# The 64 sample tokens leave the dense expert products, and the split of the weight pieces is divided between two engines

## The edit

The dense products lose the 64 sample tokens: width TD = 512 instead of 576. The gate matrices, one-hot units and hidden tiles are made for 512 tokens (TB = 32 tokens a gate block, 16 blocks; EARLY = 10, so 40 kept tiles and nine kept groups). The sample tokens' 64 x 128 experts are fetched as rows: 64 gathers of 128 rows of u, then 64 of v, each 128 x 2048 numbers (two experts for each of 64 tokens). VectorE multiplies a gathered u row by the token's x, held in `aux`, and sums it (`dot`); after Gelu and weight it adds weighted v rows in `aux` (`row_sum`). TensorE transposes x before and the sums after (`turned_rows`). In groups from the second piece pair on (`P_ROUND`) ScalarE makes `wh`, GpSimd only `wl`. PSUM is used by bank, results of v rotate over four banks, and `added`, `gated` and `low` work on PSUM directly. The steady loop is written out.

```diff
-TB = 48
-NTB = T // TB
+TD = 512
+TB = 32
+NTB = TD // TB
-EARLY = 8
+EARLY = 10
-QUERY_ORDER = ("q q s q q s" + " q q p s" * 6 + " p" * 5 + " t" + " p" * 5).split()
+QUERY_ORDER = ("q q s q q s" + " q q p s" * 6 + " p" * 6 + " t" + " p" * 8).split()
+SP_N = H * TOPK // SP_COPIES          # 64
+ROWS = 2
+STEADY = 8 * (EARLY - 1)
+DOT_AT = [s + 5 for s in range(SP_N)]
+SUM_AT = [STEADY + 16 * (s // G2) + 2 * (s % G2) + 1 for s in range(SP_N)]
+STEP_AT = DOT_AT + SUM_AT
+GATHER_AT = [1, 3] + [a + 3 for a in STEP_AT[:-ROWS]]
...
@@ SyncE: reload of a kept hidden tile
             if g or k >= 2:
-                sp.wait_ge(S["m_done"], G2 * g + k - 1)
+                sp.wait_ge(S["m_lo"], G2 * g + k - 1)
...
@@ GpSimd
-        on(P_F // 2 + 3, N_PIECES // 2)
+        def gather(s):
+            r_ = s % ROWS
+            if s == 0:
+                pool.wait_ge(S["picks_ready"], 2 * SP_COPIES)
+                pool.wait_ge(S["turned"], 1)
+            elif s < ROWS:
+                for u in range(2):
+                    pool.wait_ge(S[f"hid_kept{u}"], 16 * KEPT // 2)
+            else:
+                pool.wait_ge(S["row_done"], s - ROWS + 1)
+            j = s % SP_N
+            pool.indirect_dma_start(out=rows[r_][:, :], out_offset=None, in_=u_in if s < SP_N else v_in,
+                                    in_offset=bass.IndirectOffsetOnAxis(ap=expert[:, j:j + 1], axis=0)
+                                    ).then_inc(S[f"row_in{r_}"], 16)
+        on(P_F // 2 + 3, HPV)
+        for p in range(2 * HPV, N_PIECES):
+            for s, slot_ in enumerate(GATHER_AT):
+                if slot_ == p - 2 * HPV:
+                    gather(s)
+            i, u = divmod(p, 2)
+            if p < P_ROUND:
+                split(i, u, wh, wl, p - 1)
+            else:
+                pool.wait_ge(S["hi_done"], p + 1)
+                pool.tensor_tensor(wl[u][:, :, :], wr[u][:, :, :], wh[u][:, :, :].bitcast(F32),
+                                   ALU.subtract).then_inc(S["lo_done"], 1)
...
@@ ScalarE
+        def high(n, source):
+            act.wait_ge(S["m_done"], n + 1)
+            act.activation(yp[:, n % (2 * G2), 0:TD], source, ACT.Copy).then_inc(S["m_hi"], 1)
+        def event(slot_):
+            p = 2 * HPV + slot_ + 2
+            if P_ROUND <= p < N_PIECES:
+                if p == P_ROUND:
+                    act.wait_ge(S["lo_done"], P_ROUND)
+                act.wait_ge(S[f"raw_full{p % 2}"], 16 * (p // 2) + 16)
+                act.wait_ge(S["piece_used"], p - 1)
+                act.activation(wh[p % 2][:, :, :], wr[p % 2][:, :, :], ACT.Copy).then_inc(S["hi_done"], 1)
...
         for g in range(EARLY - 1):
             for d in range(KD // 2):
                 if d % 2 == 0:
                     k = d // 2
-                    act.wait_ge(S["m_done"], G2 * (g + 1) + k + 1)
-                    act.activation(p_high(yp, G2 * ((g + 1) % 2) + k), halves(mm[k % 2][:, :]), ACT.Copy
-                                   ).then_inc(S["m_hi"], 1)
+                    high(G2 * (g + 1) + k, gl[k % 2][:, :])
+                event(8 * g + d)
+        for g in range(EARLY, NG):
+            hp, at_ = HPS + 8 * (g - EARLY), STEADY + 16 * (g - EARLY)
+            for k in range(G2):
+                event(at_ + 2 * k)
+                act.wait_ge(S["piece_used"], 2 * (hp + k) + 2)
+                act.activation(bank(k % 2, k // 2), bank(k % 2, k // 2), ACT.Gelu).then_inc(S["gelu_done"], 1)
+                event(at_ + 2 * k + 1)
+                high(G2 * g + k, bank(k % 2, k // 2))
+            for d in range(KD // 2):
+                event(at_ + 8 + d)
...
@@ VectorE
+        def added(d, x):
+            j = 2 * d + x
+            dve.tensor_tensor(mg[:, j, 0:TD], mg[:, j, 0:TD], bank(x, d % 2), ALU.add
+                              ).then_inc(S[f"evacuated{x}"], 1)
+        def dot(s):
+            r_ = s % ROWS
+            if s == 0:
+                wait("turned", 1)
+            wait(f"row_in{r_}", 16 * (s // ROWS + 1))
+            dve.scalar_tensor_tensor(rows[r_][:, :], rows[r_][:, :], 1.0, wide_aux, ALU.mult, ALU.mult,
+                                     accum_out=hid[:, s:s + 1]).then_inc(S["row_done"], 1)
+        for g in range(EARLY - 1):
+            def after(d):
+                if d % 2 == 0:
+                    kept_gated(g + 1, d // 2)
+                sparse(8 * g + d)
+            collect(HPV + 4 * g, g, lambda d: kept_low(g + 1, d // 2) if d % 2 else None, after)
...
@@ TensorE
-        def joined(p):
+        def dense(p, low_at, half=0):
             def passes(k):
-                yield wh, 0, p[:, k, 0:PH], 0, 0
-                yield wl, 0, p[:, k, 0:HT], 1, 1
-                yield wh, 1, p[:, k, PH:2 * PH], 0, 0
-                yield wh, 1, p[:, k, 2 * PH:2 * T], 1, 0
-                yield wl, 1, p[:, k, PH:PH + HT], 1, 1
+                yield wh, half, p[:, k, 0:TD], 0, 0
+                yield wh, half, p[:, k, low_at:low_at + TD], 1, 0
+                yield wl, half, p[:, k, 0:TD], 1, 1
```

More of the change, by code:

```diff
@@ L239, in trunk_program @@
     gsum = r.take("gsum", [128, NBL * H])
[L240 to L252, removed]
+    spare = at["CV"] + 4 * CONST["upper"][0]
+    r = Region(spare, at["CV"] + 4 * CONST["iota16"][0])
+    expert = r.take("expert", [128, SP_N], U32)
+    weight = r.take("weight", [128, SP_N])
+    hid = r.take("hid", [128, SP_N])
     ps = [nc.alloc_psum_tensor(f"ps{i}", [128, 2, 512], F32) for i in range(2)]
@@ L282, in both, with bank, by_token_block @@
         return ps[slot][:, :, 0:HT]
[L284 to L299, removed]
+    def bank(slot, half):
+        return ps[slot][:, half, 0:TD]
+    def by_token_block(t):
+        return t.rearrange("p (a t) -> p a t", t=TB)
     def heads(t, n=C):
@@ L958, in gmats @@
                         act.wait_ge(S["piece_used"], 2 * hp + 2)
-                        act.activation(halves(gl[b][:, :]), both(b), ACT.Gelu).then_inc(S[f"evacuated{b}"], 1)
+                        act.activation(gl[b][:, :], bank(b, 0), ACT.Gelu).then_inc(S[f"evacuated{b}"], 1)
         weigh(0, 0, 0)
@@ L1519, in _ @@
                           ALU.mult).then_inc(S["pick_done"], 1)
+        wait("pick_done", 1)
+        for c in range(SP_COPIES):
+            own = slice(c * SP_W, (c + 1) * SP_W)
+            mine = lambda t: t[own, SP_BLOCK, :, c:TOPK:SP_COPIES]
+            dve.scalar_tensor_tensor(heads(expert[own, :], TOPK // SP_COPIES), mine(pick[0]), float(NK),
+                                     mine(pick[1]), ALU.mult, ALU.add).then_inc(S["picks_ready"], 1)
+            dve.tensor_copy(heads(weight[own, :], TOPK // SP_COPIES), mine(gate)).then_inc(S["picks_ready"], 1)
+        wait("picks_ready", 2 * SP_COPIES)
         wait("pickT_done", 1)
@@ L1583, in added, with low, collect @@
+        def low(g, k):
+            n = G2 * g + k
+            wait("m_hi", n + 1)
+            dve.tensor_tensor(yp[:, n % (2 * G2), TD:2 * TD], bank(k % 2, k // 2),
+                              yp[:, n % (2 * G2), 0:TD].bitcast(F32), ALU.subtract
+                              ).then_inc(S[f"evacuated{k % 2}"], 1)
+        def added(d, x):
+            j = 2 * d + x
+            dve.tensor_tensor(mg[:, j, 0:TD], mg[:, j, 0:TD], bank(x, d % 2), ALU.add
                               ).then_inc(S[f"evacuated{x}"], 1)
[L1585 removed]
+        def collect(hp, g, between=lambda d: None, after=lambda d: None):
@@ new lines, in _ @@
+        for g in range(EARLY - 1, NG - 1):
+            at_ = STEADY + 16 * (g + 1 - EARLY)
+            for k in range(G2):
+                sparse(at_ + 2 * k)
+                gated(g + 1, k)
+                sparse(at_ + 2 * k + 1)
+                if k < G2 - 1:
+                    low(g + 1, k)
+            collect(HPS + 8 * (g + 1 - EARLY) + G2, g, lambda d: low(g + 1, G2 - 1) if d == 0 else None,
+                    lambda d: sparse(at_ + 8 + d))
+        wait("sums_added", SP_COPIES)
@@ new lines, in turned_rows, with event @@
+        def turned_rows():
+            for k in range(KD):
+                last = pe.transpose(wide_aux[:, 128 * k:128 * k + 128], rows[0][:, 128 * k:128 * k + 128],
+                                    const("ident"))
+            return last
+        def event(slot_):
+            if slot_ == SUMS_TURNED_AT:
+                pe.wait_ge(S["staged"], 2)
+                turned_rows().then_inc(S["turned"], 1)
+        for k in range(COVER):
+            product(HPU + k, 0, k % 2, EV_U[k % 2] + k // 2, dense(xp, T, k // 2), 2)
+            if k == 2:
+                pe.wait_ge(S["staged"], 1)
+                pe.wait_ge(S["gmat_out"], TD // 4)
+                turned_rows().then_inc(S["turned"], 1)
@@ L2051, in _ @@
-        values(HPS + 8 * (NG - EARLY), NG - 1, 1, [e - KD // 2 for e in EV_END])
+            hp, at_ = HPS + 8 * (g + 1 - EARLY), STEADY + 16 * (g + 1 - EARLY)
+            for k in range(G2):
+                product(hp + k, 0, k % 2, base[k % 2] + k // 2 - 1, dense(xp, T, k // 2), 2)
```

(4 more changed lines are left out.)

331 lines of the change are left out of this document (171 added, 160 removed).

## What the kernel has to compute

```python
q = (x @ w_q).reshape(n, 8, 2, 128)
s = einsum('nhpd,hpkd->nhpk', q, sub_keys)          # 8 heads, 2 halves, 128 keys
top_s, top_i = top_k(s, 16)
...                                                  # the best 16 of 16 x 16 pairs
idx = take_along_axis(cand_i, pos);  gate = softmax(best_s)
hid = gelu(einsum('td,thkd->thk', x, u_tab[idx]))    # u_tab, v_tab: 16384 x 2048
out = einsum('thk,thkd->td', hid * gate, v_tab[idx])
```

## Baseline

| | |
|---|---|
| time, median of 3 runs | 5441.86 us (5441.51 to 5442.24) |
| profiled execution: span from first to last instruction | 5440.2 us |
| the profiled execution's own time | only this span is shown for it |
| TensorE / VectorE / ScalarE / GpSimd busy | 5346.2 / 2340.7 / 784.0 / 2790.0 us |
| mean granted TensorE clock | 0.996 |
| DMA | 571.51 MB, mean 105 GB/s |
| end of search, one-hot stage, end of TensorE's pieces | about 2179, 2244 to 2543, about 5415 us |

### One profiled run, no edit

The page is one execution under the profiler, slowest core; times in us unless marked ns, Lnnn a source line. Parts: engine busy times, 40 slices in busy tenths (PEclk is TensorE's granted clock), DMA queues, the critical chain, the costliest instruction groups (busy, mean ns, idle before and its releaser), DMA issues.

```text
span 5440.2 us, 97170 instructions
## 1 busy us (share of the span) xinstructions
PE 5346.2 (98%) x38870; PEld 5236.9 (96%) x38870; DVE 2340.7 (43%) x3887; ACT 784.0 (14%) x1693; POOL 2790.0 (51%) x1576
## 2 busy tenths in 40 slices
PE   7999999999999899999999999999999999999998
PEld 6999999999999899999999999999999999999997
DVE  7833342223421698486554333333333333333334
ACT  5520000111100100486000000000000000000001
POOL 4554444444555456433555555555555555555554
PEclk9999999999999999999999999999999999999999
DMA  3332222223343222356333222222222222222222
GB/s 111 99 112 77 76 81 82 95 95 119 120 160 105 82 84 94 130 165 211 139 129 111 100 93 95 99 95 93 101 95 99 94 94 100 94 91 102 94 91 93
DMA packets 232911, 571.51 MB, mean 105 GB/s; under 512 B 53904, under 2 KB 103312, under 8 KB 227472
## 3 DMA queue, kind: packets, MB, share of 16 engines
q1 hardware_dynamic: 232592, 566.54, 30.6%
HBM read 492.19 MB, written 74.28 MB: 104 GB/s over the span
## 4 chain that ended last, share of the span: by engine, by line
PE 97%; DVE 2%; issue 0%; ACT 0%; DMA 0%; POOL 0%; SPq 0%; DVEq 0%; ACTq 0%; POOLq 0%
PE ps L1685 90%; PE aux L2008 2%; PE aux L1841 2%; PE ps L1718 0%; PE aux L1969 0%; DVE nt L1058 0%; PE aux L1749 0%; PE aux L1909 0%; DVE rst L1076 0%; DVE oa L1526 0%; DVE mg L1058 0%; DVE xl L1064 0%; PE aux L1911 0%; DMA mg<-in_x 0%; PE aux L1935 0%
## 5 line engine op out<-in xcount | busy, mean ns | idle before, releaser
L627 POOL CAST wh<-wr 128x1024 fp32r<-128x1024 f32 x782 | 834.1, 1067 | 2536.5 <-PE ps L1685 1434.0
L629 POOL TENSOR_TENSOR wl<-wr,wh 128x1024 fp32r<-128x1024 f32 x782 | 1942.4, 2484 | 62.6
L1685 PE MATMUL ps<-xp,wh 128*128 128x288 f32 (+1 forms) x7552 | 1811.3, 323 | 0.0
L1685 PE MATMUL ps<-yp,wh 128*128 128x432 f32 (+1 forms) x6144 | 1611.7, 336 | 0.0
L1685 PE MATMUL ps<-xp,wl 128*128 128x288 f32 x4544 | 1327.7, 292 | 0.0
L1685 PEld LDWEIGHTS ps<-xp,wh 128*128 128x128 f32 x7552 | 1241.5, 188 | 18.9
L1685 PE MATMUL ps<-yp,wl 128*128 128x288 f32 x4096 | 1206.0, 294 | 0.0
L1685 PEld LDWEIGHTS ps<-yp,wh 128*128 128x128 f32 x6144 | 1040.6, 188 | 21.0
L1685 PE MATMUL ps<-xh,wh 128*128 128x288 f32 x3296 | 991.3, 301 | 1.6 <-DVE yt L1355 1.6
L1685 PE MATMUL ps<-xl,wh 128*128 128x288 f32 x3296 | 972.3, 295 | 0.0
L1685 PE MATMUL ps<-xh,wl 128*128 128x288 f32 x3296 | 968.9, 294 | 0.0
(11 more groups left out here) (269 smaller groups left out, 3802.0 us busy)
## 6 DMA issues: line engine op xcount, KB each, us to landing
wr<-in_w SPq DMA_DIRECT2D x786, 512.0 KB, 3.3
gates_s<-gbuf SPq DMA_DIRECT2D x12, 3072.0 KB, 11.9
gtile<-gates_s SPq DMA_DIRECT2D x32, 1152.0 KB, 6.3
gl<-hid_s SPq DMA_DIRECT2D x32, 288.0 KB, 3.7
hid_s<-gl SPq DMA_DIRECT2D x28, 288.0 KB, 4.5
qkv<-qkv_s SPq DMA_DIRECT2D x9, 768.0 KB, 5.6
mg<-in_x SPq DMA_DIRECT2D x4, 1152.0 KB, 12.6
qkv_s<-lo SPq DMA_DIRECT2D x16, 288.0 KB, 2.9
```

The lines of the kernel that those rows point to most:

```text
L627: pool.tensor_copy(high[u][:, :, :], wr[u][:, :, :]).then_inc(S["hi_done"], 1)
L629: pool.tensor_tensor(low[u][:, :, :], wr[u][:, :, :], high[u][:, :, :].bitcast(F32), ALU.subtract).then_inc(S["lo_done"], 1)
L1685: mm_ = pe.matmul(two(out) if len(moving.shape) == 3 else out, weights[w][:, t, :], moving, start=first and t == tiles_[0] and not more, s ...
```

## Measured

Faster: a run takes 6.4% less time than it did.

The changed kernel takes 5093.52 us in the median (5086.4 to 5097.98, four runs), against 5442.05 for the kernel before on the same chip: a ratio of 0.9358, with a 95% interval of 0.9345 to 0.9372. That is 348.5 us faster, inside the range of 4980 to 5100, and 65.5 us above the forecast of 5028. The profiled execution of it, 5086.4 us, is the shortest of the four; what is read from its trace is therefore some 7 us kinder than the median.

The account below looks back on a forecast made before the run. TensorE, 98% busy, mostly on weight products, was taken as the bound. Gains 442 + 16 - 4 = 454 us less 40 of kept-group waits gave 414, so 5028 us; own range 5003 to 5060, 8-in-10 range 4980 to 5100.

Parts of the forecast that it names:

- rival (b): Gathers land in 10 to 12 us beside two other streams, adding 32 to 96 us: 5060 to 5125; chance 0.15.
- The width: Dense products on TensorE: 4096 tiles at 0.680 us with 512-wide matmuls, 2785 us against 3227, gaining 442 us.
- Bound (c): Dense products: all matmul cost goes with columns, 0.699 us a tile, 5106 us in total; chance 0.04.
- The one-hot products: One-hot stage: 128 units instead of 144 at 1.01 us, gaining 16 us; a unit every 2.37 us.
- The weight path: Making weight halves: ScalarE 1.06 us, GpSimd 2.40, 3.6 with handovers, under TensorE's 5.44 a piece; no wait in steady groups.
- The kept groups: Nine groups with hidden values back from HBM: TensorE waits 3.5 to 6.5 us each, taken as 4.4, costing 40 us.
- The gathers themselves: 128 gathers: 1 us issue on GpSimd, 6.3 us landing, traffic 337 GB/s against 429 seen; costed at nothing.
- VectorE's hold on the gathers: Shared port on GpSimd's gather issues: at the page's 3.1 us an issue, 128 would cost some 13 us in all.
- The fixed cost of a matmul: TensorE matmuls: some 13 ns independent of width, from rows at 288 and 432 columns, against the page's 2.5 ns.
- Rival (a): Nothing waits in the kept groups: 4988 us; chance 0.13.
- (d): Dense products: the page's matmul rule holds at 512 columns, 0.648 us a tile, 131 us less, 4897; chance 0.02.
- (e): GpSimd builds gather descriptors so slowly that it sets the weight path's pace: slower than before, about 5500; chance 0.03.

Follow-up runs that it names:

- run 8: Changed kernel with ScalarE rounding before it copies and the first two hidden tiles of each next kept group loaded two pieces earlier: 5022.3 us.
- run 10: Kernel of run 8 with the gated hidden values beginning 128 bytes later in SBUF: 4982.39 us, 0.9157 of the kernel before.
- Run 2: Changed kernel with GpSimd making both halves of every weight piece and ScalarE out of the weight path: 5057.75 us.
- run 4: Changed kernel without 62 of the 64 gathers of the kept groups: 5042.36 us.
- run 5: Changed kernel with the first two hidden tiles of the next kept group loaded two pieces earlier: 5033.0 us.
- run 1: Changed kernel with ScalarE rounding the piece after next before it copies the gated hidden tile: 5038.63 us.
- runs 9: Changed kernel, v products of 21 steady groups reading activations at different row and low-half distances; output not the reference's: v tiles 0.680 to 0.700 us.
- 12: Changed kernel with weight tiles 128 bytes later against the moving operands (gated hidden values moved by 256, activations not): 5096.5 us.
- 11: Changed kernel with everything in SBUF 128 bytes later, weights and moving operands alike: 5091.33 us.

## Review

### Why the prediction was right in direction, and 65 us short

The measured 5093.5 us lie in the range of 4980 to 5100, with 6.5 us to spare, but outside the forecast's own range of 5003 to 5060. The wider range was stretched upwards for rival (b), gathers that land too late for VectorE, and that is not what cost the time. That the number is inside it is in part luck. One of the prediction's own signs of being wrong came true: the steady groups take 88.3 us, not 87.0. Step by step:

- *The width.* The line through 288 and 432 columns gave 0.680 a tile, and u tiles take 0.680 to the last digit. For v it failed. The step that was wrong is "4096 x 0.680": half of the tiles have an operand that begins otherwise than the weights, and cost 0.700. 2048 x 0.020 = 41 us, and the chip gives 39.9 (runs 8 and 10). In the kernel before, a tile costs 0.787 us in u and in v alike, so its trace could not warn of it. Bound (c) of the same term, 0.699, happens to be v's value, but not for its reason: u refutes the rule behind it.
- *The one-hot products.* Better than forecast. 64 units lie between two `wl` starts, 2265.02 and 2411.37: 2.29 us for two tiles and a unit, against 2.37. 128 units x 0.08 = 10 us. Why a unit is cheaper is open.
- *The weight path.* Right in the steady groups: 1.06 and 2.40 us, no wait. Run 2 shows that who rounds does not matter there.
- *The kept groups.* Mechanism and place right, size too small: 40 us forecast, 71 measured (changed kernel less run 8, in the medians). In the profiled execution, which is 7 us shorter than the median, 466.8 us less 9 x 64 x 0.700 are 63.6: 42.8 of waits, about 14 of tiles at the 1.2 GHz level (eight times about three, 0.58 each), the rest in gaps of some tenths of a us. The undersized term is the landing of the hidden tile. I took 3.5 to 7.2 us from a trace without gathers and costed their traffic at nothing. With them it is 8.7, and taking them out gives 51 us (run 4), taking the lateness out by an earlier load 60.5 (run 5). The level of the clock behind a long wait was not in the sum. The 0.35 us at every second piece came out as 0.15.
- *The gathers themselves.* The issue was taken as 1 us and is 0.95, and it costs nothing directly. Landing was taken as 6.3 and is 8.3 in the median of the kept stretch, 7.9 over all (5.7 to 10.3), under the room of 9 in the median. VectorE waited 20.6 us for rows in 21 cases. TensorE did not pay for it, as run 8 shows, where VectorE waited 38 us for rows. Rival (b) priced the gathers' landing; what did harm was their effect on someone else's. VectorE was busy 66% of the kept stretch (298 of 450 us), not the 80% forecast.
- *VectorE's hold on the gathers.* It is there and it is small. L1663, a wide product with both operands in SBUF, took 4482 ns, where a row product of the same width takes 2282. The other way round, the 30 issues that began beside a VectorE instruction with both operands in SBUF took 1.22 to 1.48 us in place of 0.95. The 46 that began beside one with an operand in PSUM (L1638, L1645) took 0.95. None ran beside a row product, so the runs do not show whether that would hold one up. The page SBUF — State Buffer of the Trainium skill (the first section) has a transfer issued on GpSimd go from 620 to 3100 ns beside a VectorE copy; in this trace no gather began beside a copy, and no issue took over 1479 ns.
- *The fixed cost of a matmul.* It stays at 13 ns at 512 columns, 0.2267 less 512 x 0.417 ns. The page TensorE: Matmul & The Clock Gate of the Trainium skill (Part 1) gives about 2.5 ns, which it measured on bf16 matmuls; this kernel's fp32r matmuls do not show it at any of three widths (288, 432, 512).
- *Rival (a)*, nothing waits, 4988: run 10 is nearly that kernel, at 4982.4, with the 10 us of the one-hot products in it.
- *Rivals (d) and (e)* fell: no tile took less than 0.68, and GpSimd is busy 2442 us, 48%.

Sum against the forecast: +40 (v tiles) + 31 (kept groups, 71 for 40) - 10 (one-hot) = +61, of 65.5. The last 4 us are not explained.

### What to carry to other kernels

When a change adds traffic, cost it at the landing of the transfers that were there before and that someone waits for, not only at the new ones: bandwidth to spare did not keep 256 KB from taking more than twice as long. In an in-order queue, put what feeds the bottleneck ahead of what waits for a load, and issue that load where its buffer comes free. Where a product's time per tile differs between two operands of the same shape, compare the addresses at which operand and weights begin.

### What the runs showed of the hardware that was not expected

- Matmuls of 512 fp32r columns: 0.2267 us start to start where moving operand and weights begin alike past a multiple of 256 bytes, 0.2333 where they begin 128 bytes apart (runs 9, 10, 12; unmoved in 11). Why is open. In the kernel before, with 288 and 432 columns, u and v tiles cost the same 0.787 us.
- After TensorE idled 3.8 us, to 2819.65, the granted clock was 0.50 from 2820.4 to 2823.0, the 1.2 GHz level: two tiles of 1.28 us, then one of 0.88. Waits of up to 1.2 us left no such mark in run 5.
- A gather of 128 rows of 8 KB: 0.95 us of issue on GpSimd, 1.22 to 1.48 where it began beside a VectorE instruction with two SBUF operands (30 of 30), and 8.3 us to land in a stretch that moved 271 GB/s; the plain load of 256 KB beside it went from 3.7 to 8.7 us.
- A VectorE row product with one operand in SBUF and one in PSUM took 2.28 us, within 20 ns, beside GpSimd's work. Those with both operands in SBUF stretched, as in the earlier trace rows: the gating from 0.69 to 3.11 us in run 1.
